# Seven-product groups in a feed-forward product: thirty instead of twenty-seven, a drain in two steps, one remainder operation for four sums

**Trace summary.** How to read it: one execution, slowest core, us unless ns; L and a number is a source line. 1 busy time by engine, 2 the same in 40 slices (tenths; PEclk the granted TensorE clock), 3 DMA queues, 4 the chain that set the end, 5 groups by cost and what they waited for, 6 DMA issues and landing times.

```text
span 1088.7 us, 13929 instructions
## 1 busy us (share of the span) xinstructions
PE 1084.2 (100%) x5611; PEld 921.5 (85%) x5611; DVE 809.7 (74%) x890; ACT 571.6 (52%) x723; POOL 24.6 (2%) x43
## 2 busy tenths in 40 slices
PE   9999999999999999999999999999999999999998
PEld 8888888888888888888888888888888888888886
DVE  6587757666656685676699898666776678889998
ACT  6487757565554524445465454344454455554561
POOL 1000101010000000000000000000000000000000
PEclk9999999999999999999999999999999999999999
DMA  9757655557555825655656557466666655655852
GB/s 305 261 181 223 187 183 159 177 177 239 173 162 169 287 97 165 189 189 176 226 178 232 194 194 243 157 185 191 190 175 209 213 176 195 230 195 193 288 214 78
DMA packets 108047, 213.83 MB, mean 196 GB/s; under 512 B 6784, under 2 KB 38016, under 8 KB 107472
## 3 DMA queue, kind: packets, MB, share of 16 engines
q1 hardware_dynamic: 107216, 209.61, 59.5%
q0 software_dynamic: 624, 3.21, 1.0%
q10 hardware_dynamic: 144, 0.13, 0.0%
HBM read 210.83 MB, written 2.10 MB: 196 GB/s over the span
## 4 chain that ended last, share of the span: by engine, by line
PE 98%; DVE 1%; issue 0%; ACT 0%; DVEq 0%
PE low_ps L793 11%; PE low_ps L630 10%; PE high_ps L793 9%; PE high_ps L815 8%; PE high_ps L813 8%; PE high_ps L814 8%; PE low_ps L526 6%; PE low_ps L522 6%; PE low_ps L524 6%; PE low_ps L799 5%; PE high_ps L799 5%; PE low_ps L635 5%; PE low_ps L813 2%; PE low_ps L815 2%; PE low_ps L814 2%; PE high_ps L571 1%
## 5 line engine op out<-in xcount | busy, mean ns | idle before, releaser
L1299 DVE TENSOR_TENSOR w_lo<-w_raw,w_hi 128x1024 fp32r<-128x1024 f32 x175 | 213.3, 1223 | 135.9 <-ACT w_hi L972 134.7
L972 ACT ACTIVATE w_hi<-w_raw 128x1024 fp32r<-128x1024 f32 x175 | 185.2, 1060 | 191.1 <-PE low_ps L526 70.8
L793 PE MATMUL low_ps<-x1T,w_hi 128*128 128x512 f32 x512 | 177.3, 393 | 0.0
L793 PE MATMUL high_ps<-x1T,w_hi 128*128 128x512 f32 x448 | 155.0, 393 | 0.0
L630 PE MATMUL low_ps<-xT,w_hi 128*128 128x512 f32 x448 | 144.2, 398 | 0.0
L799 PE MATMUL low_ps<-x1T,w_lo 128*128 128x256 f32 x512 | 139.3, 278 | 0.0
L1623 DVE TENSOR_TENSOR w_lo<-w_raw,w_hi 128x1024 fp32r<-128x1024 f32 x72 | 87.2, 1224 | 64.5 <-ACT w_hi L1171 64.5
L1171 ACT ACTIVATE w_hi<-w_raw 128x1024 fp32r<-128x1024 f32 x72 | 76.1, 1060 | 88.7 <-PE low_ps L793 43.4
L799 PE MATMUL high_ps<-x1T,w_lo 128*128 128x256 f32 x448 | 122.1, 278 | 0.0
L815 PE MATMUL high_ps<-w_hi,hid 128*128 128x512 f32 x290 | 112.4, 388 | 0.0
L813 PE MATMUL high_ps<-w_hi,hid 128*128 128x512 f32 x290 | 112.4, 388 | 0.0
(11 more groups left out here) (216 smaller groups left out, 1909.1 us busy)
## 6 DMA issues: line engine op xcount, KB each, us to landing
w_raw<-in_w_ff SPq DMA_DIRECT2D x208, 512.0 KB, 4.4
w_raw<-in_w_in SPq DMA_DIRECT2D x93, 512.0 KB, 3.8
more_raw<-in_w_ff SPq DMA_DIRECT2D x42, 512.0 KB, 5.3
w_raw<-in_w_out SPq DMA_DIRECT2D x32, 512.0 KB, 3.7
x_raw<-in_x_turned SPq DMA_DIRECT2D x8, 256.0 KB, 5.6
y<-in_x SPq DMA_DIRECT2D x8, 256.0 KB, 4.7
side_raw<-in_w_ff SPq DMA_DIRECT2D x4, 512.0 KB, 6.8
w_raw<-in_w_in SPq DMA_DIRECT2D x6, 256.0 KB, 4.8
```

What stands on the lines that cost most here:

```text
L793: return pe.matmul(banks[:, b, :], w_hi[:, slot, cols], x1T[:, t, :, :].rearrange("p h t -> p (h t)"), start=(t == 0 and not lows_open), s ...
L972: act.activation(w_hi[:, slot, :], w_raw[:, slot, :], ACT.Copy).then_inc(w_rounded, units)
L1299: dve.tensor_tensor(w_lo[:, slot, :], w_raw[:, slot, :], w_hi[:, slot, :].bitcast(F32), ALU.subtract).then_inc(w_split, units)
```

**Starting point.**

| | before |
|---|---|
| time, median of 3 runs (lowest, highest) | 1090.58 us (1090.52, 1090.99) |
| span of the profiled execution | 1088.7 us |
| TensorE matmuls busy | 1084.2 us (100%) |
| VectorE busy | 809.7 us (74%) |
| ScalarE busy | 571.6 us (52%) |
| granted TensorE clock | 9 tenths or more in all 40 slices |
| one remainder operation of 128x1024 (second product) | 1.22 us |
| remainders of a fast pair's own blocks, 128x1536 | 1.76 us |
| two remainder operations of a plain pair | 2.35 us |
| VectorE idle ahead of the drain of the first pass, and ahead of `add_high` there | 1.88 us, 2.02 us |

**Reference program.**

```python
hdn = jnp.square(jax.nn.relu(jnp.einsum('bsd,df->bsf', x, w_ff1[l])))   # 256 x 8192
ff_out = jnp.einsum('bsf,fd->bsd', hdn, w_ff2[l])                       # 256 x 2048
x = layer_norm(DEEPNORM_ALPHA * x + ff_out, ln2_g[l], ln2_b[l])
```

**Change tried.** Fast pairs become a list: the second pair of chunks 1 to 14, as before, and now also the first pair of chunk 1; the exception for chunk 14 (`MIXED`) in the third pass goes. So the passes have 7, 7, 8 and 8 fast pairs instead of 6, 6, 7 and 8. The remainders of the four sums are one operation of 2048 columns that waits for both of ScalarE's roundings. The drain has a first step, which reads the low banks into `mid` (three operations and ScalarE's copy), and a second, `add_low`, which adds `mid` to `y1` later. At the end of the first and third pass the order of VectorE's and ScalarE's work is changed.

```diff
-MIXED = CHUNKS_FF - 2
-BLOCKS = [12 if c == MIXED else 11 if c in FAST_CHUNKS else 8 for c in range(CHUNKS_FF)]
+DOUBLE = 1
+FAST_PAIRS = [t for c in FAST_CHUNKS for t in ((TPC * c, TPC * c + 2) if c == DOUBLE else (TPC * c + 2,))]
+BLOCKS = [2 * TPC + 3 * len([t for t in FAST_PAIRS if t // TPC == c]) for c in range(CHUNKS_FF)]
...
-    fast = [t for t in tiles if t % TPC == 2 and t // TPC in FAST_CHUNKS]
+    fast = [t for t in tiles if t in FAST_PAIRS]
     opens_plain = (part, half) == (1, 0)
-    if opens_plain:
-        fast.remove(TPC * MIXED + 2)
...
         def split_sums(q):
             g = NTH[q]
-            for n in range(2):
-                cols = slice(2 * n * NC, 2 * (n + 1) * NC)
-                dve.wait_ge(fast_rounded, 3 * g + n + 1)
-                dve.tensor_tensor(sum_lo[:, cols], sum_raw[:, cols], sum_hi[:, cols].bitcast(F32),
-                                  ALU.subtract).then_inc(fast_split, 1)
+            dve.wait_ge(fast_rounded, 3 * g + 2)
+            dve.tensor_tensor(sum_lo[:, :], sum_raw[:, :], sum_hi[:, :].bitcast(F32),
+                              ALU.subtract).then_inc(fast_split, 2)
...
         def drain_low(p):
+            dve.wait_ge(first_copied, p + 1)
+            dve.tensor_tensor(mid[:, 0, :], mid[:, 1, :], low_ps[:, 3, :], ALU.subtract).then_inc(
+                mid_made, 1)
+            dve.wait_ge(mid_made, 2 * p + 1)
+            dve.tensor_tensor(mid[:, 3, :], mid[:, 0, :], low_ps[:, 2, :], ALU.subtract).then_inc(
+                mid_made, 1)
+            dve.wait_ge(mid_made, 2 * p + 2)
+            dve.tensor_tensor(mid[:, 0:4:2, :], low_ps[:, 1:2, :].to_broadcast([P, 2, NC]),
+                              mid[:, 0:4:3, :], ALU.subtract).then_inc(low_drained, 1)
...
+        def add_low(p):
+            dve.wait_ge(low_drained, p + 1)
+            if p < len(PASSES) - 1:
+                dve.wait_ge(y2_summed, 3 * (p + 1))
+            mine = y1[:, :, half_of(p)]
+            dve.tensor_tensor(mine, mine, mid[:, :, :].rearrange("p (t b) n -> p t (b n)", t=TT),
+                              ALU.add).then_inc(low_added, 1)
...
         def end_pass(p):
             q = PASS_END[p]
+            split_pair(q - 1)
+            sum_pair(q)
             drain_low(p)
-            sum_pair(q)
-            split_pair(q - 1)
             split_sums(q)
             split_own(q)
-            add_high(p)
+            add_high(p, HIGH[:2])
+            split_plain(q + 1, (0,))
+            add_high(p, HIGH[2:])
+            split_plain(q + 1, (1,))
+            add_low(p)
```

More of the change, by code:

```diff
@@ L173, in hybrid_layer @@
     relu = at("relu", [P, TT, NC], F32, 48 * KB)
[L174 to L181, removed]
+    hidden = at("hidden", [P, 14, P], F32, 48 * KB)
+    mid = at("mid", [P, 2 * TT, NC], F32, 48 * KB)
+    diag = [at(f"diag{tt}", [P, P], F32, 48 * KB + 512 * tt) for tt in range(TT)]
+    X0 = 56 * KB
     x1T = at("x1T", [P, KT, 2, SEQ], F32R, X0)
@@ L215, in hybrid_layer @@
     E0 = H0 + 121 * KB
+    small = at("small", [P, 128], F32, E0 + 8 * KB)
+    ident_t = at("ident_t", [P, P], F32, E0 + 8 * KB + 512)
     sum_raw = at("sum_raw", [P, 4 * NC], F32, E0)
@@ L221, in hybrid_layer @@
     last_raw = at("last_raw", [P, 4 * NC], F32, H0 + 24 * KB)
-    own_hi = [at("own_hi0", [P, 3 * NC], F32R, H0 + 74 * KB), at("own_hi1", [P, 3 * NC], F32R, X0)]
-    own_lo = [at("own_lo0", [P, 3 * NC], F32R, H0 + 80 * KB),
+    own_hi = [at("own_hi0", [P, 3 * NC], F32R, H0 + 77 * KB), at("own_hi1", [P, 3 * NC], F32R, X0)]
+    own_lo = [at("own_lo0", [P, 3 * NC], F32R, H0 + 83 * KB),
               at("own_lo1", [P, 3 * NC], F32R, X0 + 6 * KB)]
@@ L310, in hybrid_layer @@
     first_copied, mid_made, low_drained = sem("first_copied"), sem("mid_made"), sem("low_drained")
+    low_added = sem("low_added")
     y2_summed, tail_done, tail_summed = sem("y2_summed"), sem("tail_done"), sem("tail_summed")
@@ L462, in load_late_unit @@
         if n < FF1_PART + SLOTS:
-            sp.wait_ge(plain_split, 2 * PLAIN_END[1] - (4 if n < FF1_PART + 2 else 2))
+            last = PART_END - 3 if n < FF1_PART + 2 else PART_END - 2
+            if FAST[last]:
+                sp.wait_ge(fast_split, 3 * (NTH[last] + 1))
+            else:
+                sp.wait_ge(plain_split, 2 * (NTH[last] + 1))
         else:
@@ L834, in fast_group @@
             part, half = PASSES[p]
-            c, g = t // TPC, NTH[q]
+            c, g, b = t // TPC, NTH[q], 2 * (t % TPC)
+            more = 8 if b else 11
             first, last = g == (FAST_END[p - 1] if p else 0), g == FAST_END[p] - 1
@@ L851, in fast_group @@
             pe.wait_ge(fast_split, 3 * g + 1)
-            three(low_ps[:, 1, :], c, 9, *of_sum(0), first, last)
-            three(low_ps[:, 2, :], c, 8, *of_sum(1), first, last).then_inc(fast_used, 1)
+            three(low_ps[:, 1, :], c, more + 1, *of_sum(0), first, last)
+            three(low_ps[:, 2, :], c, more, *of_sum(1), first, last).then_inc(fast_used, 1)
             pe.wait_ge(fast_split, 3 * g + 2)
-            three(low_ps[:, 3, :], c, 10, *of_sum(2), first, last)
+            three(low_ps[:, 3, :], c, more + 2, *of_sum(2), first, last)
             pe.wait_ge(fast_split, 3 * g + 3)
-            three(low_ps[:, 0, :], c, 4, *of_own(0), first, last)
+            three(low_ps[:, 0, :], c, b, *of_own(0), first, last)
             if opens:
                 high_free(p, 3)
-            three(high_ps[:, 3, :], c, 7, *of_sum(3), opens, False).then_inc(fast_used, 1)
+            three(high_ps[:, 3, :], c, b + 3, *of_sum(3), opens, False).then_inc(fast_used, 1)
             if opens:
                 high_free(p, 0)
-            three(high_ps[:, 0, :], c, 11 if c == MIXED else 5, *of_own(1), opens, False)
-            three(high_ps[:, 1, :], c, 6, *of_own(2), opens, False).then_inc(fast_used, 1)
+            three(high_ps[:, 0, :], c, b + 1, *of_own(1), opens, False)
+            three(high_ps[:, 1, :], c, b + 2, *of_own(2), opens, False).then_inc(fast_used, 1)
         def plain_products(q, n, tt, half, opens, last, part=slice(0, NC), bank=None):
@@ L1154, in copy_low_part @@
             act.wait_ge(hid_split, i)
+            if i == FF_PARTS[1][0]:
+                act.wait_ge(low_added, 2)
             act.activation(hidden[:, 0:2 * TPC, :].rearrange("p (k h) t -> p k (h t)", h=TT),
@@ L1191, in round_sums @@
             g = NTH[q]
[L1192 to L1196, removed]
+            for n in range(2):
+                cols = slice(2 * n * NC, 2 * (n + 1) * NC)
+                act.wait_ge(fast_summed, 3 * g + (1, 3)[n])
+                act.activation(sum_hi[:, cols], sum_raw[:, cols], ACT.Copy).then_inc(fast_rounded, 1)
         def round_own(q):
@@ L1219, in copy_first, with next_pass @@
             if p:
-                act.wait_ge(low_drained, p)
-            act.activation(mid[:, 0, :], low_ps[:, 0, :], ACT.Copy).then_inc(first_copied, 1)
+                act.wait_ge(low_added, p)
+            act.activation(mid[:, 1, :], low_ps[:, 0, :], ACT.Copy).then_inc(first_copied, 1)
+        def next_pass(p):
+            q = PASS_END[p]
+            round_pair(q - 1)
+            copy_first(p)
+            round_sums(q)
+            round_own(q)
         relu_first(0)
@@ L1244, in scalar_program @@
         for q in range(6, PART_END):
-            if q in (PASS_END[0] - 1, PASS_END[1] - 1):
-                copy_first(PAIRS[q][0])
-            round_pair(q)
+            if q == PASS_END[0] - 1:
+                next_pass(0)
+            elif q != PASS_START[1]:
+                round_pair(q)
+        copy_first(1)
         for n in range(FF1_PART, FF1_PART + SLOTS):
@@ L1267, in scalar_program @@
             if q == PASS_END[2] - 1:
-                copy_first(2)
-            round_pair(q)
+                next_pass(2)
+            elif q != PASS_START[3]:
+                round_pair(q)
         copy_first(3)
@@ L1604, in square_hidden @@
             dve.wait_ge(hid_powered, f + 1)
[L1605 to L1612, removed]
+            pairs = [t for t in FAST_PAIRS if t // TPC == i]
+            for t in pairs:
+                n, b = FAST_PAIRS.index(t), 2 * (t % TPC)
+                more = 8 if b else 11
+                dve.tensor_tensor(hidden[:, more:more + 2, :],
+                                  hidden[:, b + 1:b + 2, :].to_broadcast([P, 2, P]),
+                                  hidden[:, b:b + 4:3, :], ALU.subtract).then_inc(hid_formed, 1)
+                dve.wait_ge(hid_formed, 2 * n + 1)
+                dve.tensor_tensor(hidden[:, more + 2, :], hidden[:, b, :], hidden[:, more + 1, :],
+                                  ALU.subtract).then_inc(hid_formed, 1)
+                dve.wait_ge(hid_formed, 2 * n + 2)
+                ins = dve.tensor_tensor(hidden[:, b + 1, :], hidden[:, b + 2, :], hidden[:, more + 2, :],
+                                        ALU.subtract)
+            ins.then_inc(hid_squared, 1)
         def split_hidden(i):
@@ L1624, in split_late, with split_plain @@
```

(45 more changed lines are left out.)

**After the run.** The edit cost 1.3% of the run time.

| | before | changed |
|---|---|---|
| time, median of 4 runs (lowest, highest) | 1090.62 us (1090.52, 1090.99) | 1105.09 us (1104.62, 1105.47) |
| ratio (95% interval) | | 1.0131 (1.0119 to 1.0143) |
| span of the profiled execution | 1088.7 us | 1102.9 us |
| TensorE matmuls busy | 1084.2 us | 1087.9 us |
| VectorE busy | 809.7 us | 818.0 us |

A forecast was written before the change was run, and what follows sets the result against it. The prediction took TensorE to bound the kernel, with VectorE close behind. Its terms, -2.0 (matmuls) + 11 (seams) + 1 (drift) + 2.5 (statistics) = +12.5 us, gave 1103 us, range 1094 to 1110.

The forecast's parts named there:

- a drift that did not come: Behind a seam, with no slack left: VectorE falls behind TensorE by 0.1 us a cycle, costing about 1 us.
- the statistics: Last pass: four statistics operations of some 0.6 us each on VectorE, without slack, cost 2.5 us.
- Gain of the groups: Second feed-forward product: three more groups become seven-product ones, removing 9 matmuls of 0.227 us, 2.0 us gained.
- Two spare plain groups are gone from the seam: Seams of two passes: only one plain group is left there; TensorE waits about 5.5 us at each, 11 us at two.
- VectorE's list of 27.5 us: VectorE's work at a seam while TensorE needs 20.4 us, to the next pass's second seven-product group; some 1.7 us ahead of time.
- The single operation idles VectorE 1.1 us a cycle and makes the cycle 10.4 us: Each seven-product group and its neighbour: VectorE waits for ScalarE's second rounding; cycle grows from 9.3 to 10.4 us, over TensorE's 10.2.

**Why the prediction was right, and which steps of it were wrong.**

The forecast was 1103 us (1094 to 1110) and 1105.09 us were measured: the direction, the size and the engine (VectorE, late with remainders for TensorE) were right. Two of its steps were not, others were of the wrong size, and that the sum came out within 2 us is in part luck. It counted 4.6 us too much (1.5 at the seams, 1.0 for a drift that did not come, 2.1 for the statistics) and left out 6.7 us (3.5 behind the fall of the clock, 2.2 in the first pass, 1.0 at the kernel's end).

**The main cause.** VectorE delivers the remainders of the sums (`sum_lo`), which a seven-product group of 21 matmuls needs, too late: TensorE waits 9.5 us in six waits for them, where it waited for nothing before. Two edits make that, and each was run alone. The single remainder operation of 2048 columns in the kernel before, with nothing else, took 1097.7 us, 7.0 more. The new order of work and the two-step drain at the seams, where one pass ends and the next begins, without the other two edits took 1097.7 us too, again 7.0 more. Of this second 7.0, 2.8 us is the place of the drain; the other 4.2 was not taken apart. Both edits together, with twenty-seven groups, took 1108.2 us, 17.5 more, 3.5 us beyond the sum. At the seams the waiting of the two adds up (9.3 us for 2.2 and 7.2), and the clock comes on top: it stayed at full speed in the two kernels with one of the edits, and here the groups behind the two long waits took 7.6 and 7.3 us instead of 4.76, 5.4 us in all.

The three additional seven-product groups brought 3.2 us back, 1105.1: 2.0 for their matmuls and 1.9 with a shorter stretch at the lower clock (3.5 us for 5.4), less some 0.7 in the last pass and at the kernel's end. Neither edit is the larger part. Undoing only the single operation in the changed kernel gave 1095.8 us, 9.3 less, the fall of the clock included; with twenty-seven groups, undoing either one took 10.5 us off. The old order with thirty groups was not run.

**Gain of the groups: right.** 9 matmuls of 0.227 us are 2.0 us; with two remainder operations thirty groups took 1095.8 us and twenty-seven 1097.7, a gain of 1.9.

**Two spare plain groups are gone from the seam, so VectorE's list of 27.5 us does not fit into TensorE's 20.4: wrong as a cause.** With the two plain groups put back the kernel took 1108.2 us, longer than without them, and TensorE lost the same 4.0 us at the seam. The list was summed as if VectorE could use the spare time. With the new order it can't: the program puts the last plain pair ahead of the drain (the operations that combine the low banks at the end of a pass); ScalarE can't round that pair before TensorE has freed its buffer; VectorE idled 5.94 us ahead of it, with the drain ready behind it. With thirty groups that gap has closed, which is why the list, read from that point on, came near. The drain put back ahead of the pair (twenty-seven groups, two remainder operations) gave 1094.9 us for 1097.7. Without the slower groups behind the waits, the seams of the changed kernel lose 4.7 and 4.8 us, by the forecast 5.5 each.

**The single operation idles VectorE 1.1 us a cycle and makes the cycle 10.4 us, slower than TensorE's 10.2: the idle time right (1.20 us), the cycle wrong, and its price in the wrong place.** The cycle is 10.02 us, up from 9.12: the forecast had put the old one at 9.3, the single operation takes 2.29 us where the two took 2.44 together, and 0.15 us for which VectorE had waited for ScalarE behind them goes too. So there is no drift, and the 1 us for it did not come. What the operation does is take 0.9 of the 1.1 us of slack in a cycle, and give the first half of the remainders out only with the second. The forecast counted none of the places where that slack was in use: the first pass, in which VectorE also makes hidden blocks between the groups (2.2 and 1.6 us of work in two cycles; 2.2 us lost), and the kernel's end, where VectorE now comes late to the last adds (before, it idled 1.02 us ahead of them; 1.0 us lost). The Trainium skill, "VectorE: DVE Perf Modes", section "The TRN2 errata — SBUF-src ops pay a fixed extra latency per instruction", says that one large operation pays the fixed cost once where small ones pay it each time. By that rule the trace agrees, with 0.15 us; here it buys 0.15 us and gives up 1.20.

**Four operations for the statistics of the norm cost 2.5 us in the last pass: too large, 0.4 us.** Where no long wait stood before them, in the kernel with the single operation alone, they cost 1.7 us. In the changed kernel the wait of 4.1 us and the slower group behind it may have let VectorE get ahead; no run shows that by itself.

**Not foreseen: the clock.** Behind the two long waits the granted clock fell and the next seven-product group took 6.5 us for 4.76: 3.5 us in all, of which some 0.3 us is found behind shorter waits without a fall too (4.9 us for such a group).

**What to carry to other kernels.**

An operation that is joined from two, to save a fixed cost, waits for the later of its inputs and gives its result at one time: compare the 0.15 us saved with the time in which the engine had worked on the first half while its neighbour made the second (here 1.2 us, in nearly every cycle). Where an engine runs its list in order, place work by when its input is ready: a drain that is ready goes ahead of an operation that waits for a buffer, not behind it, and spare time at a seam is worth only what the order lets into it. And before spending slack, look for the stretches in which it is used already, as the one in which the same engine prepares something else.

**What the hardware showed.**

The granted clock of TensorE fell behind idle times of 3.65 and 3.80 us in the changed kernel, of 3.66 and 3.80 us with the same two edits and twenty-seven groups, and of 2.44 us where the second step of the drain was moved; it stayed at full speed behind 1.73 us and less. At the first seam of the changed kernel it did not fall with the wait itself; its busy time by stretch:

```profile
core 0: us, PE busy (x) PEld busy (x) DVE busy (x) ACT busy (x) POOL busy (x), PEclk, DMA share, GB/s
636.00:638.00 2.00, 0.00 (x0) 0.00 (x0) 2.00 (x2) 2.00 (x3) 0.00 (x0) 1.00 0.00 0
638.00:640.00 2.00, 1.97 (x8) 1.61 (x9) 2.00 (x2) 0.85 (x1) 0.00 (x0) 0.90 0.00 0
640.00:642.00 2.00, 2.00 (x6) 1.54 (x5) 2.00 (x3) 0.00 (x0) 0.00 (x0) 0.50 0.51 150
642.00:644.00 2.00, 2.00 (x8) 1.60 (x7) 1.62 (x2) 0.92 (x1) 0.00 (x0) 0.75 0.94 303
```

1.00 while TensorE idled, 0.50 (1.2 of 2.4 GHz) only when it was at work again; its matmuls from 638.03 to 639.53 us still started every 0.23 us. It was not so each time. With the same two edits and twenty-seven groups the clock fell while TensorE still idled (it waited until 639.26):

```profile
638.00:639.00 1.00, 0.00 (x0) 0.00 (x0) 1.00 (x1) 1.00 (x2) 0.00 (x0) 0.64 0.00 0
639.00:640.00 1.00, 0.74 (x2) 0.64 (x3) 1.00 (x2) 1.00 (x2) 0.00 (x0) 0.50 0.00 0
```

The group behind took 7.6 us there, 2.9 more than at full speed, for a wait of nearly the same length. So a wait is paid a second time, with 1.7 to 2.9 us in the five cases of these traces. The Trainium skill, "TensorE: Matmul & The Clock Gate", section "HAM oscillation — how this bites in real kernels", describes this: a wait between bursts makes the next burst start at the lower clock. In all five cases the trace agrees that the burst behind the wait is slowed, and in three of them it is so from its start. It differs at the first seam of the changed kernel and behind the wait of 2.44 us: there the burst started at full speed and slowed some 1.5 us later.
